# Dilated attention on eight cores: values that stand beside columns of ones, a third of the sums' first copies on ScalarE, and first scores behind two zeroings

### What does this kernel compute?

```python
DILATED = ((128, 1), (512, 4), (2048, 16))
...
def banded_causal_attention(q, k, v, reach):
    ...
    s = jnp.einsum('...nqd,...nkd->...nqk', qb, kb) * (hd ** -0.5)
    s = jnp.where(mask, s, -jnp.inf)
    m = jnp.max(s, axis=-1, keepdims=True)
    p = jnp.exp(s - m)
    den = jnp.sum(p, axis=-1, keepdims=True)
    o = jnp.einsum('...nqk,...nkd->...nqd', p, vb) / den
    lse = (m + jnp.log(den))[..., 0]
...
def dilated_attention(q, k, v):
    for window, dil in DILATED:
        o, lse = banded_causal_attention(split(q), split(k), split(v), window // dil)
        ...
    wts = jax.nn.softmax(jnp.stack(lses), axis=0)
    return jnp.sum(wts[..., None] * jnp.stack(outs), axis=0)
```

### Which lines change?

- The three value buffers in the input projection are filled with 1.0 in place of 0.0, so that each head's 64 value columns stand beside 64 columns of ones. One product for each head gives its sums on 64 partitions and its denominators on the other 64: 4 or 6 products for a unit. `onespad` goes.
- The two halves of a unit's bank are now the two heads; before, they were sums and denominators.
- ScalarE makes the copy of dilation 16's sums; VectorE has the adds alone.
- For each 512 positions ScalarE's Ln and VectorE's final product are two instructions of 64 partitions each.
- The first scores wait for the two zeroings of their own buffer of queries; GpSimd waits for its four zeroings before its masks.

```diff
         for v in self.v:
-            e.memset(v[:], 0.0).then_inc(cx.pool_z.sem, 1)
+            e.memset(v[:], 1.0).then_inc(cx.pool_z.sem, 1)
...
-                e.wait_ge(cx.pool_q.sem, cx.pool_q.at(4))
+                e.wait_ge(cx.pool_q.sem, cx.pool_q.at(2 if c == 0 else 4))
...
-            for den in range(2):
+            for hh in range(2):
                 for k, (n, lo, hi, at) in enumerate(parts):
-                    for hh in range(2):
-                        w = cx.onespad[:, hh, :] if den else v[:, n % 32, hh, :]
-                        i = e.matmul(out[:, 256 * den + at:256 * den + at + hi - lo], w, self.p[n % self.RING][:, hh, lo:hi],
-                                     start=k == 0 and hh == 0, stop=k == len(parts) - 1 and hh == 1)
+                    i = e.matmul(out[:, 256 * hh + at:256 * hh + at + hi - lo], v[:, n % 32, hh, :],
+                                 self.p[n % self.RING][:, hh, lo:hi], start=k == 0, stop=k == len(parts) - 1)
...
-            e.activation(out=rc[:], in_=self.acc[c % 2][:, 1, tsl(t)], func=AF.Ln).then_inc(cx.act_dl.sem, 1)
+            e.activation(out=rc[0:64, :], in_=self.acc[c % 2][64:128, 0, tsl(t)], func=AF.Ln)
+            e.activation(out=rc[64:128, :], in_=self.acc[c % 2][0:64, 1, tsl(t)], func=AF.Ln).then_inc(cx.act_dl.sem, 1)
...
+        def copy(u):
+
+            c = u // 48
+            qs, _ = self.queries(2 * u)
+            e.wait_ge(cx.pe_o.sem, cx.pe_o.at(u + 1))
+            e.wait_ge(cx.dve_at.sem, cx.dve_at.at(8 * (c - 1)))
+            e.activation(out=self.acc[c % 2][:, :, qs], in_=cx.ps[4 + u % 4][:].rearrange("p (a n) -> p a n", a=2),
+                         func=AF.Copy).then_inc(cx.act_acc.sem, 1)
 
         for n in range(384 + self.LAG + 8):
             if n < 384:
                 exp(n)
+            u, odd = divmod(n - self.LAG - 2, 2)
+            if odd and 0 <= u < 192 and u % 48 < 16:
+                copy(u)
             f = self.final(n, 4)
...
-            if b < 32:
-                e.wait_ge(cx.dve_at.sem, cx.dve_at.at(8 * (c - 1)))
-                e.tensor_copy(out=acc, in_=ps).then_inc(cx.dve_acc.sem, 1)
+
+            if b < 64:
+                e.wait_ge(cx.act_acc.sem, cx.act_acc.at(16 * (c + 1)))
             else:
-
-                e.wait_ge(cx.dve_acc.sem, cx.dve_acc.at(48 * c + 16 * (b // 32)))
-                e.tensor_tensor(out=acc, in0=acc, in1=ps, op=ALU.add).then_inc(cx.dve_acc.sem, 1)
+                e.wait_ge(cx.dve_acc.sem, cx.dve_acc.at(32 * c + 16))
+            e.tensor_tensor(out=acc, in0=acc, in1=ps, op=ALU.add).then_inc(cx.dve_acc.sem, 1)
...
-            e.tensor_tensor(out=self.o[f % 3][:], in0=self.acc[c % 2][:, 0, tsl(t)], in1=self.rc[f % 2][:],
-                            op=ALU.mult).then_inc(cx.dve_at.sem, 1)
+            for hh in range(2):
+                rows = slice(64 * hh, 64 * hh + 64)
+                i = e.tensor_tensor(out=self.o[f % 3][rows, :], in0=self.acc[c % 2][rows, hh, tsl(t)],
+                                    in1=self.rc[f % 2][rows, :], op=ALU.mult)
+            i.then_inc(cx.dve_at.sem, 1)
...
             e.memset(q[64:128, 0, :], 0.0).then_inc(cx.pool_q.sem, 1)
             e.memset(q[0:64, 1, :], 0.0).then_inc(cx.pool_q.sem, 1)
+        e.wait_ge(cx.pool_q.sem, cx.pool_q.at(4))
```

More of the change, by code:

```diff
@@ L485, in pool_masks, with copied, summed @@
         return (n + 1) // 3
+    def copied(self, u):
+        return 16 * (u // 48) + min(16, u % 48)
+    def summed(self, cx, u):
+        k = self.copied(u + 1)
+        return (cx.act_acc, k) if u % 48 < 16 else (cx.dve_acc, u + 1 - k)
     def pe(self, e, cx):
@@ L505, in unit @@
                 e.wait_ge(cx.v_in[pi].sem, cx.v_in[pi].at((2, 4, 4)[pi] * (c + 1)))
-            e.wait_ge(cx.dve_acc.sem, cx.dve_acc.at(u - 3))
+            if u >= 4:
+                s, k = self.summed(cx, u - 4)
+                e.wait_ge(s.sem, s.at(k))
             e.wait_ge(cx.dve_m.sem, cx.dve_m.at(m + 2 - self.pool_masks(m + 1)))
@@ L545, in reciprocal @@
             rc = self.rc[f % 2]
-            e.wait_ge(cx.dve_acc.sem, cx.dve_acc.at(48 * c + 34 + 2 * t))
+            e.wait_ge(cx.dve_acc.sem, cx.dve_acc.at(32 * c + 18 + 2 * t))
             e.wait_ge(cx.dve_at.sem, cx.dve_at.at(f - 1))
-            e.activation(out=rc[:], in_=self.acc[c % 2][:, 1, tsl(t)], func=AF.Ln).then_inc(cx.act_dl.sem, 1)
+            e.activation(out=rc[0:64, :], in_=self.acc[c % 2][64:128, 0, tsl(t)], func=AF.Ln)
+            e.activation(out=rc[64:128, :], in_=self.acc[c % 2][0:64, 1, tsl(t)], func=AF.Ln).then_inc(cx.act_dl.sem, 1)
             e.wait_ge(cx.act_dl.sem, cx.act_dl.at(f + 1))
             e.activation(out=rc[:], in_=rc[:], func=AF.Exp, scale=-1.0).then_inc(cx.act_dr.sem, 1)
+        def copy(u):
[5 more added lines that the diff above has]
+                         func=AF.Copy).then_inc(cx.act_acc.sem, 1)
         for n in range(384 + self.LAG + 8):
@@ L593, in dve @@
             u, odd = divmod(n - self.LAG - 2, 2)
-            if odd and 0 <= u < 192:
+            if odd and 0 <= u < 192 and u % 48 >= 16:
                 add(u)
@@ L651, in close @@
         for s, k in ((cx.pe_s, 384), (cx.pe_o, 192), (cx.act_p, 384), (cx.act_dl, 32), (cx.act_dr, 32),
-                     (cx.dve_m, 256), (cx.pool_m, 128), (cx.dve_acc, 192), (cx.dve_at, 32), (cx.pool_q, 4), (cx.q_in, 4),
+                     (cx.dve_m, 256), (cx.pool_m, 128), (cx.dve_acc, 128), (cx.act_acc, 64), (cx.dve_at, 32), (cx.pool_q, 4), (cx.q_in, 4),
                      (cx.k_in, 4), (cx.v_in[0], 8), (cx.v_in[1], 16), (cx.v_in[2], 16), (cx.a_out, 32)):
@@ L1602, in build_program @@
         Sig(nc, "act_" + n) for n in ("square", "ln", "rstd", "headsq", "headln", "headrstd", "v", "gatec", "conv2")]
-    cx.act_p, cx.act_y, cx.act_sg, cx.act_kt, cx.act_vg, cx.act_n, cx.act_stb, cx.act_yt, cx.act_dl, cx.act_dr = [
-        Sig(nc, "act_" + n) for n in ("exp", "tap2", "silu", "keys", "gate", "normed", "statebf", "yt", "denln", "denrecip")]
+    cx.act_p, cx.act_y, cx.act_sg, cx.act_kt, cx.act_vg, cx.act_n, cx.act_stb, cx.act_yt, cx.act_dl, cx.act_dr, cx.act_acc = [
+        Sig(nc, "act_" + n) for n in ("exp", "tap2", "silu", "keys", "gate", "normed", "statebf", "yt", "denln", "denrecip", "copied")]
     cx.dve_xn, cx.dve_qk, cx.dve_ch, cx.dve_y1, cx.dve_y0, cx.dve_ob, cx.dve_m, cx.dve_acc, cx.dve_at = [
@@ L1648, in build_program @@
     cx.epsc = A.alloc([128, 1], F32, persist=True)
-    shapes = {"ones": (128,), "bdones": (128,), "onespad": (2, 128), "ident": (128,), "amask2": (2, 256)}
+    shapes = {"ones": (128,), "bdones": (128,), "ident": (128,), "amask2": (2, 256)}
     consts = {n: A.alloc([128] + list(s), BF16, persist=True) for n, s in shapes.items()}
-    cx.ones, cx.bdones, cx.onespad, cx.ident, cx.amask2 = [consts[n] for n in shapes]
+    cx.ones, cx.bdones, cx.ident, cx.amask2 = [consts[n] for n in shapes]
     staged = {n: A.alloc([128] + list(s), F32) for n, s in shapes.items()}
@@ L1672, in _ @@
         def _(e):
-            e.wait_ge(cf_in.sem, 16 * 6)
+            e.wait_ge(cf_in.sem, 16 * 5)
             for n in shapes:
```

### Where does the old version spend its time?

The page is one execution under the profiler, slowest core; times in us unless marked ns, Lnnn a source line. Parts: engine busy times, 40 slices in busy tenths (PEclk is TensorE's granted clock), DMA queues, the critical chain, the costliest instruction groups (busy, mean ns, idle before and its releaser), DMA issues. The chain is left out here.

```text
span 4363.8 us, 66471 instructions; the slowest of 8 cores (4322.1 to 4363.8 us)
## 1 busy us (share of the span) xinstructions
PE 3841.2 (88%) x18912; PEld 1769.0 (41%) x18912; DVE 2645.5 (61%) x4445; ACT 2008.3 (46%) x3898; POOL 465.1 (11%) x613
## 2 busy tenths in 40 slices
PE   5877799967995799999579999999999899999999
PEld 2333345533442344444234444444444344444444
DVE  2433388857564476667265666566665687777774
ACT  3544356644332243334146666555556444444442
POOL 1000133410110011001021111111110000000000
PEclk9988899988997899999799999999999899999999
DMA  6376644156558666555655464533222555555554
GB/s 133 104 135 131 153 120 109 50 175 161 183 188 152 175 191 214 193 163 184 202 141 154 136 184 128 157 109 101 73 73 66 185 171 193 183 195 182 190 174 143
DMA packets 297806, 660.47 MB, mean 151 GB/s; under 512 B 26096, under 2 KB 116848, under 8 KB 292592
## 3 DMA queue, kind: packets, MB, share of 16 engines
q1 hardware_dynamic: 289952, 588.07, 42.7%
q0 software_dynamic: 7504, 68.16, 9.7%
HBM read 606.84 MB, written 154.14 MB: 174 GB/s over the span
## 5 line engine op out<-in xcount | busy, mean ns | idle before, releaser
L847 DVE SCALAR_TENSOR_TENSOR sb<-ps,sb,sb 128x511 f32<-128x511 f32 (+1 forms) x1408 | 1029.0, 743 | 650.9 <-ACT sb L793 631.8
L757 PE MATMUL ps<-sb,sb 128*128 128x512 bf16 x5632 | 1271.5, 382 | 144.5 <-DMA sb<-ffn_up_b 132.8
L1101 PE MATMUL ps<-sb,sb 128*128 128x512 bf16 x4160 | 978.2, 384 | 76.5 <-ACT sb L1249 33.3
L791 ACT ACTIVATE sb<-ps,sb 128x512 f32<-128x512 f32 x704 | 478.7, 682 | 1002.7 <-PE ps L757 1001.7
L757 PEld LDWEIGHTS ps<-sb,sb 128*128 128x128 bf16 x5632 | 552.7, 98 | 830.1 <-issue 183.6
L731 PE MATMUL ps<-sb,sb 128*128 128x512 bf16 x3328 | 751.4, 381 | 38.2 <-DMA sb<-l_wo_b 23.6
L1101 PEld LDWEIGHTS ps<-sb,sb 128*128 128x128 bf16 x4160 | 403.4, 99 | 541.5 <-issue 112.8
L731 PEld LDWEIGHTS ps<-sb,sb 128*128 128x128 bf16 x3328 | 326.2, 98 | 437.6 <-issue 50.9
L203 PE MATMUL ps<-sb,sb 128*128 128x512 bf16 x1600 | 373.8, 389 | 67.8 <-ACT sb L248 54.1
L798 ACT ACTIVATE sb<-sb 128x512 f32<-128x512 f32 x352 | 221.7, 630 | 220.2 <-DVE sb L883 220.0
L1257 ACT ACTIVATE sb<-sb,sb 128x512 bf16<-128x512 f32 x248 | 178.1, 718 | 238.7 <-DVE sb L1363 228.8
(11 more groups left out here) (103 smaller groups left out, 3260.0 us busy)
## 6 DMA issues: line engine op xcount, KB each, us to landing
sb<-ffn_up_b SPq DMA_DIRECT2D x352, 512.0 KB, 6.0
sb<-ffn_dn_b SPq DMA_DIRECT2D x128, 704.0 KB, 5.5
sb<-x2T SPq DMA_DIRECT2D x192, 256.0 KB, 4.9
sb<-xT SPq DMA_DIRECT2D x128, 256.0 KB, 8.8
x3T<-sb SPq DMA_DIRECT2D x128, 256.0 KB, 2.2
sb<-x3T SPq DMA_DIRECT2D x128, 256.0 KB, 4.7
ffn_up_b<-ffn_up_f POOLq DMA_DIRECT2D x10, 2048.0 KB, 17.3
sb<-v0p SPq DMA_DIRECT2D x32, 512.0 KB, 7.3
```

The lines of the kernel that those rows point to most:

```text
L757: i = e.matmul(cx.ps[U % 5][:], self.wu[m % 4][:, kc, half * 128:(half + 1) * 128], self.xn[ti % 2][:, kc, :], start=kc == 0, stop=kc == 7)
L791: e.activation(out=self.y[m % 3][:, half, :], in_=cx.ps[U % 5][:], func=AF.Identity, scale=cw[:, self.l, j + 22 * half, 2:3])
L847: e.scalar_tensor_tensor(out=y, in0=cx.ps[U % 5][:, 0:NT - s], scalar=cw[:, l, j + 22 * half, k:k + 1], in1=y, op0=ALU.mult, op1=ALU.add). ...
L1101: m = e.matmul(cx.ps[i % 4][:], lhs(kc), rhs(kc), start=kc == 0, stop=kc == K - 1)
```

### How fast was the old version?

| | us |
|---|---|
| time, median of 3 runs | 4388.24 (4363.6 to 4446.37) |
| the profiled execution: time | 4366.19 |
| the profiled execution: span of the slowest core | 4363.8 |
| attention, first score product to last value product | 532 to 901 |
| PE, DVE, ACT busy in 532 to 902 (370 us) | 336.38, 315.06, 225.41 |

### Did it help?

Change in run time: +0.91%.

The kernel after takes 4430.66 us (median of 13 runs, 4400.22 to 4841.56), the kernel before, run beside it, 4398.85 us (13 runs, 4361.34 to 4901.39). Some executions of every kernel are longer than the rest, with a lower clock on some of the cores, and every ratio in this document compares the others alone. The ratio is 1.0091 with a 95% interval of 1.0056 to 1.0126: slower by 0.9%, or 40 us. The predicted range ended at 4400.

The account below looks back on a forecast made before the run. It took TensorE to bound dilation 16, ScalarE then taking over, VectorE dilation 4, and no full engine dilation 1. 14 + 5 - 8 = 11 us less, 4388 to about 4377; with the profiled execution at 4366, it said 4374, between 4340 and 4400.

Parts of the forecast that it names:

- Dilation 1, 2 us a pair lost: Attention, dilation 1: no engine full; each finish gains an Ln and a product, VectorE comes to 31.3 us; 8 us lost.
- Dilation 16, 3.5 us a pair gained: Attention, dilation 16: TensorE bounds it; fewer products bring a pair from 33 to 29.5 us, 14 us over four pairs.
- the step that four products take half the time of eight: Attention, dilation 16: a unit's eight products take 0.84 us, four should take 0.42, giving back 6.7 us a pair.
- The copies as the new limit of dilation 16: Attention, dilation 16: with the sums' copy ScalarE comes to 27.7 or 34.1 us a pair and keeps part of the gain.
- Dilation 4, no gain because VectorE was full: Attention, dilation 4: VectorE, busy 28.50 of 29 us, keeps adds and masks, so halving TensorE's products gives 0.
- The start, 5 us gained: Start of attention: two zeroings of 3.50 us come off the first scores' wait; values' load and masks leave 5 us gained.

### Why was the prediction wrong?

The prediction was 4374 us, between 4340 and 4400, as a sum of 11 us less: 14 us gained in dilation 16, 5 at the start and 8 lost in dilation 1. The kernel took 4430.66 us against 4398.85, 0.9% slower by the ratio (1.0091, 1.0056 to 1.0126). **The main cause that the runs show is the second Ln on ScalarE for each 512 positions of dilation 1**, where Ln and the final product were one instruction each of 128 partitions and are two of 64. It lies in a loop that sets the pace there: ScalarE's exponentials, the mask, TensorE's unit, VectorE's add, and then ScalarE's Ln, which waits for that add ahead of the next exponentials. A round that took 4.64 us before takes 5.28 after, and the other rounds of a pair grew by the same 0.63 to 0.64 us. With this Ln split put alone into the kernel before, the attention stage grew from 370.0 to 388.1 us; with both splits, Ln and final product, taken out of the kernel after, it fell from 387.3 to 368.2 us. **And the gain that was to outweigh it, in dilation 16, did not come, as TensorE's clock halved with its products.** The forecast for the stage was 6 us less (14 gained, 8 lost), and it is 17.3 us longer: about 14 us of the difference are the missing gain and 11 the splits, which cost 19.4 in place of 8; dilation 4 gave 2.3 us back.

**Dilation 1, 2 us a pair lost: right in its direction, mis-sized.** The prediction saw that Ln waits for the adds, but set the added Ln and product against the engines' busy sums, and VectorE came out at 31.3 us, "a little over the 30". Measured, dilation 1 went from 124.0 to 140.6 us over four pairs, 4.2 a pair, and the finishes that run on into the next pair come on top. The right term was a product of two rows that were at hand: 32 finishes times the 0.63 us of an Ln is 20.2 us, and the splits alone cost 19.4. The row of Ln had the sign too: of its 29.0 us of idle time 28.9 were a wait for VectorE's adds, so ScalarE's chain was serial there, however idle the engine. VectorE, which the prediction named, has next to no part: with the Ln split alone in the kernel before the stage took 388.1 us, with the product split too 389.4, so the second product of 0.78 to 0.79 us added 1.3 us to the stage.

The Trainium skill, "ScalarE: Activation LUTs", section "What ACT_TABLE_LOAD costs", gives an instruction with immediate scale and bias, on a tile of 128 partitions, 186 ns and 0.833 ns for each element of a lane. By that, as an estimate, 512 elements come to 613 ns. The trace is near it, with 628 ns for 64 partitions and 630 to 631 for 128: here the time goes by the elements of a lane and not by the lanes.

**Dilation 16, 3.5 us a pair gained: the step that four products take half the time of eight failed.** Eight took 0.84 us at a granted clock of 1.00 and four take 0.82 at 0.50; from the first of them to the next score it was 0.68 us and is 0.61. TensorE stayed busy 15.00 of 15 us, and a unit went from 2.04 to 2.00 us. With each value product issued twice in the kernel after, the clock was at 1.00 again wherever units follow each other steadily, the eight took 0.84 us, and the whole stage was only 3.5 us longer. What TensorE did at either level: in 15 us it made 48 products with the halved units, at 0.50, and 72 or 80 with the full ones, at 1.00, busy 15.00 us by the profile in each. The score products hide this: they read the queries at a stride of 16, and the two of a unit take 1.55 us at either clock. The few units of four products that still had the full clock, all in the kernel without the splits, took 1.71 to 1.72 us, 0.35 us from the first product to the next score, so the gain was there to be had: at 2.04 less 1.72 us a unit it would have been, as an estimate, 20 us over 64 units. But hardly any unit had that clock, and without the splits dilation 16 came to 133.5 us over four pairs, where it was 133.7 before and 14 less was forecast. A busy share of 100% didn't say that the clock would stay.

The Trainium skill, "TensorE: Matmul & The Clock Gate", section "What's actually happening", says that the throttled clock is the default and activity releases it, with 1.2 and 2.4 GHz as the two levels. The windows agree in the levels, at 0.50 and 1.00, and in the direction: with the value products issued twice the mean clock of dilation 16 went from 0.51 to 0.92.

**The copies as the new limit of dilation 16: wrong, and without cost.** ScalarE, which makes the first copies of the sums after, was to become the limit, at 0.63 or 1.03 us a copy. A copy takes 1.09 us there. But the copies put alone into the kernel before they changed nothing (370.1 against 370.0 us), and with them back on VectorE in the kernel after dilation 16 kept 136.7 of 137.0 us.

**Dilation 4, no gain because VectorE was full: the reading was wrong, and the clock hid most of it.** Over four pairs it fell from 105.6 to 103.3 us, and to 97.2 with the copies on VectorE, with as many adds and masks as ever; with the products issued twice it was 105.6 again. VectorE was busy 28.50 of 29 us, but TensorE 29.00 of 29, and its products were what could give. Before, the stretch took 26.4 us a pair. In the kernel after it takes 24.3 to 24.4 in the five of 24 stretches whose mean clock is 0.96 or more, and 26.1 to 26.5 in the 19 where the clock dips to a mean of 0.82 to 0.89. That the sum came near the forecast of nothing is luck.

**The start, 5 us gained: mis-sized.** The first scores wait for two zeroings of 3.50 us fewer, and 5 of the 7 us were to be won. From the last product of the input projection to the first score it was 28.4 us and is 27.6, or 25.5 in a second set of runs of the same kernel. What had waited for the zeroing waits for the queries' load now (groups of the score products, 515 to 925 us, before and after):

```profile
L496 PE MATMUL ps<-sb,sb 128*128 128x512 bf16 x300 | 171.1, 624 | 39.6 <-POOL sb L600 27.3 <-ACT sb L540 12.3
L506 PE MATMUL ps<-sb,sb 128*128 128x512 bf16 x300 | 180.5, 656 | 51.9 <-DMA sb<-qT 26.4 <-ACT sb L550 25.3
```

**Range and what stays open.** The mechanism of the loss is shown for the stage, which accounts for 17.3 of some 40 us. In the profiled executions the mean span of the cores grew by 27.2 us (4344.3 to 4371.5), of which 5.3 lie in the input projection and 4.4 between attention and the MLP. Neither is shown to be the change's: the input projection took 458.0 us in a second set of runs of the same kernel and 458.0 to 467.0 in kernels with the same projection, and the fastest run of that second set took 4377.95 us, where the fastest of the first 13 took 4400.22. One kernel, the one without the splits, came to ratios of 1.0002 and 1.0056 in two sets of runs. So it isn't settled how much of the measured 0.9% beyond the stage's 0.4% the change causes.

### What carries over to other kernels?

Price an added instruction by the loop that it enters and not by its engine's busy share: where an engine waits for a result that hangs on its own last output, its idle time is no slack, and one instruction more costs its whole duration in every round (0.64 us a round here, for an Ln of 0.63). Splitting an instruction by partitions doubled its cost on ScalarE (two of 0.63 us for one) and nearly so on VectorE (two of 0.78 for one of 0.89). Before counting on fewer TensorE products, ask whether the clock will hold: here half of the products took the same time at half of the clock.

### What did the runs show of the hardware that was not expected?

- TensorE at 15.00 busy us of 15 was granted 0.50 of its clock when four narrow value products stood beside two strided score products in a unit, and 1.00 when eight did.
- Score products that read at a stride of 16 cost the same at either clock: one of 512 columns and one of 256 together take 1.56 us at 0.50 and 1.54 to 1.55 at 1.00.
- In the kernel before, at 1.00, the next product starts 0.90 to 0.91 us after a score product of 512 columns at a stride of 16, 0.44 us at a stride of 4 and, at the least, 0.22 us in dilation 1, where the queries lie side by side.
- In dilation 4 of the kernel after, stretches alike until the clock dipped took 26.2 us with a dip and 24.4 without one.
- The copy of 512 f32 from PSUM into places 16 apart took 1.09 us on ScalarE and 1.03 on VectorE, close to each other.
